# The final store of y split by rows instead of by columns

**Trace summary.** How to read it: one execution, slowest core, us unless ns; L and a number is a source line. 1 busy time by engine, 2 the same in 40 slices (tenths; PEclk the granted TensorE clock), 3 DMA queues, 4 the chain that set the end, 5 groups by cost and what they waited for, 6 DMA issues and landing times.

```text
span 465.6 us, 5978 instructions; the slowest of 8 cores (462.8 to 465.6 us)
## 1 busy us (share of the span) xinstructions
PE 368.5 (79%) x2346; PEld 185.2 (40%) x2346; DVE 62.1 (13%) x199; ACT 68.5 (15%) x187; POOL 15.1 (3%) x26
## 2 busy tenths in 40 slices
PE   0998989999996789988867787666867698666685
PEld 0932325899992343323222222222222432223344
DVE  0300101110158930000000100000000310000000
ACT  1200001200185351111110010000200121010200
POOL 1000000000024400000000000000000000000000
PEclk9999999999997899998998798999998799989999
DMA  7999999999999999999999999999999999999995
GB/s 220 324 342 342 341 345 338 346 341 348 341 345 340 348 336 335 350 343 336 352 342 343 342 350 343 338 350 343 349 346 345 341 343 345 345 334 343 341 330 188
DMA packets 13251, 156.13 MB, mean 335 GB/s; under 512 B 1516, under 2 KB 2668, under 8 KB 3880
## 3 DMA queue, kind: packets, MB, share of 16 engines
q1 hardware_dynamic: 12528, 154.65, 96.8%
q10 hardware_dynamic: 696, 1.11, 0.7%
HBM read 154.85 MB, written 0.91 MB: 334 GB/s over the span
## 4 chain that ended last, share of the span: by engine, by line
DMA 98%; issue 1%; PE 0%; SPq 0%; ACT 0%; DVE 0%; ACTq 0%; DVEq 0%
DMA w_sb<-stream 98%; PE psum L923 0%; SPq L407 0%; SPq L416 0%; ACT w_sb L652 0%; ACT x_room_sb L647 0%; PE psum L934 0%; ACT rms_sb L594 0%; DVE r_sb L1141 0%; SPq L430 0%; DVEq L1140 0%; ACTq L651 0%; ACTq L593 0%; ACTq L646 0%
## 5 line engine op out<-in xcount | busy, mean ns | idle before, releaser
L763 PE MATMUL psum<-w_sb,norm_room_sb 128*64 128x512 f32 (+2 forms) x640 | 143.6, 595 | 39.3 <-DMA w_sb<-stream 33.8
L763 PEld LDWEIGHTS psum<-w_sb,norm_room_sb 128*64 128x64 f32 x640 | 49.3, 146 | 124.6 <-issue 119.8
L763 PE MATMUL psum<-w_sb,hidden_room_sb 128*64 128x512 f32 x176 | 44.5, 645 | 17.8 <-DMA w_sb<-stream 17.7
L708 PE MATMUL psum<-w_sb,norm_room_sb 128*32 128x512 f32 (+1 forms) x576 | 53.5, 522 | 4.3 <-DMA w_sb<-stream 4.2
L735 PE MATMUL psum<-hidden_room_sb,w_sb 128*128 128x96 f32 x352 | 39.7, 275 | 0.0
L735 PEld LDWEIGHTS psum<-hidden_room_sb,w_sb 128*128 128x128 f32 x352 | 39.5, 192 | 0.4 <-issue 0.4
L708 PEld LDWEIGHTS psum<-w_sb,norm_room_sb 128*32 128x32 f32 x576 | 19.8, 110 | 36.6 <-issue 33.5
L763 PEld LDWEIGHTS psum<-w_sb,hidden_room_sb 128*64 128x64 f32 x176 | 14.1, 146 | 45.5 <-issue 45.5
L923 PE MATMUL psum<-w_sb,hidden_room_sb 128*64 128x128 f32 (+2 forms) x182 | 22.6, 378 | 6.5 <-DMA w_sb<-stream 6.5
L1158 DVE SCALAR_TENSOR_TENSOR w_sb<-psum,r_sb,norm_room_sb 128x512 f32<-128x512 f32 (+1 forms) x9 | 6.4, 707 | 156.0 <-PE psum L763 100.5
L683 PE MATMUL psum<-x_room_sb,w_sb 128*128 128x96 f32 x96 | 13.1, 300 | 11.3 <-DVE x_room_sb L983 11.3
(11 more groups left out here) (111 smaller groups left out, 141.6 us busy)
## 6 DMA issues: line engine op xcount, KB each, us to landing
w_sb<-stream SPq DMA_DIRECT2D x70, 2048.0 KB, 12.2
w_sb<-stream SPq DMA_DIRECT2D x3, 1024.0 KB, 9.1
w_sb<-stream SPq DMA_DIRECT2D x2, 768.0 KB, 8.6
w_sb<-stream SPq DMA_DIRECT2D x2, 512.0 KB, 8.8
w_sb<-stream SPq DMA_DIRECT2D x2, 384.0 KB, 8.7
w_sb<-stream SPq DMA_DIRECT2D x4, 128.0 KB, 7.5
x_gains_sb<-x_gains ACTq DMA_DIRECT2D x1, 404.0 KB, 9.7
w_sb<-stream SPq DMA_DIRECT2D x1, 256.0 KB, 7.4
```

What stands on the lines that cost most here:

```text
L708: mm = pe.matmul(psum[s * GROUP:(s + 1) * GROUP, EARLY_BANK[t] + g, 0:2 * width], xn[:, k, g * GROUP:(g + 1) * GROUP], weights(c, at + 2 * ...
L763: mm = pe.matmul(psum[half_rows(h), b, 0:rhs[h].shape[-1]], lhs[h], rhs[h], start=start, stop=stop)
```

**Timings so far.**

| | before |
|---|---|
| time, median of 3 runs | 467.46 us |
| time of the profiled execution | 467.49 us |
| its span, slowest core (core 1) | 465.6 us |
| spans of the 8 cores | 462.8 to 465.6 us |
| PE busy | 368.5 us (79%) |
| DVE busy | 62.1 us (13%) |
| ACT busy | 68.5 us (15%) |
| DMA queue of the stream | 154.65 MB, 96.8% of 16 engines' span |
| mean rate over the span | 335 GB/s |
| `y` stores: SyncE, ScalarE | 160 KB, 96 KB |

**Task.**

```python
for l in range(DEPTH):                       # 2 layers, D_MODEL 1024
    x = x + 0.5 * swiglu(rmsnorm(x, norm_g[l, 0]), ffn_w_in[l, 0], ffn_w_out[l, 0])
    h = rmsnorm(x, norm_g[l, 1])
    # layer 0: gated and depthwise convolutions; layer 1: causal pooling
    x = x + mixer(h)
    x = x + 0.5 * swiglu(rmsnorm(x, norm_g[l, 2]), ffn_w_in[l, 1], ffn_w_out[l, 1])
y = rmsnorm(x, final_norm_g)
```

**Modification.** The last two stores are cut along the partitions. SyncE stores partitions 64 to 127 and ScalarE partitions 0 to 63, each with all 512 columns (2048 bytes of each partition). Since each half holds columns of both scalings, each store waits for both semaphores, `y_first` (ScalarE's scaling) and `y_second` (VectorE's). The scalings stay as they were.

```diff
@@ SyncE
             sp.dma_start(a["new_b"], ext_b[:, :, :]).then_inc(stored, 16)
+            sp.wait_ge(y_first, 1)
             sp.wait_ge(y_second, 1)
-            sp.dma_start(a["y"][:, Y_COLS[1]], y[:, Y_COLS[1]]).then_inc(stored, 16)
+            sp.dma_start(a["y"][half_rows(1)], y[half_rows(1)]).then_inc(stored, 16)
             sp.wait_ge(stored, 16 * 7)
@@ ScalarE
             act.wait_ge(y_first, 1)
-            act.dma_start(a["y"][:, Y_COLS[0]], y[:, Y_COLS[0]]).then_inc(stored, 16)
+            act.wait_ge(y_second, 1)
+            act.dma_start(a["y"][half_rows(0)], y[half_rows(0)]).then_inc(stored, 16)
```

**Estimate beforehand.** The prediction took the weight stream as the bound, with 98% of the span. It summed +0.05 us for the issue and -0.1 to 0 for the packets to practically nothing, and forecast 467.4 us, between 466.8 and 468.0.

**After the run.** About level: a run takes 0.15% more time than it did.

| | before | after |
|---|---|---|
| median time, 22 runs each | 467.68 us (467.03 to 468.62) | 468.49 us (467.56 to 470.11) |
| ratio | | 1.0015 (95% interval 1.0009 to 1.0022) |
| profiled execution: time, span of core 1 | 467.49, 465.6 us | 468.54, 466.6 us |
| spans of the 8 cores | 462.8 to 465.6 us | 464.8 to 466.6 us |
| tail, median of 8 cores | 2.87 us (2.84 to 2.96) | 3.73 us (3.56 to 3.84) |

The change makes the kernel slower by 0.15%, 0.81 us between the medians. The "tail" is read on each core: from the start of ScalarE's last scaling (128x192) to the end of the span. What the cores do before it is the same work in both kernels and drifts by some us from core to core, so the tail shows a sub-microsecond change that a span hides.

What follows compares the result with a forecast made beforehand.

Steps and rivals of the forecast that it cites:

- the sum: Last stores: +0.05 us for the issue, -0.1 to 0 for the packets; nothing beside a limit of 0.93 us (0.2%).
- the issues start up to 0.1 us later: Last stores: SyncE's issue, waiting for ScalarE's scaling too, slips by about 0.05 to 0.1 us.
- filled by bytes already: Final transfer: the same 256 KB runs about 464.0 to 465.05 us at 285 to 384 GB/s, filling all engines.
- fewer, larger packets: Final transfer: 128 data packets instead of 256 save perhaps 0.1 us, an estimate from the spread of rates.
- its 0.5 us: End of the kernel: the completion after the last byte, about 0.5 us, stays.
- the last issue, ScalarE's, sets the end: Last stores: ScalarE's issue, today at 463.28 us, sets the end and stays near 463.3 us.
- one more wait: ScalarE's last store: it waits for a scaling that has long ended and loses at most some 0.02 us.
- The way to the other side: Final stores: 64 rows dealt to fewer of 16 engines, transfer 1.05 to 2.1 us, time 468.5 us; slower had chance 0.04.
- the weight stream: Whole kernel: waits for DMA w_sb<-stream take 98% of the span, and the change touches nothing of that.
- within 0.2%: Whole kernel's time: the change stays within 0.2% of before, given a chance of 0.93.

**Why the prediction was wrong.**

The main cause: cutting y into halves of 64 neighbouring partitions made the final stores slow in two places that nothing hides, as the kernel's last action is to wait for them. The tail, from the start of ScalarE's last scaling to the end of a core's span, took 3.73 us instead of 2.87 us (medians of 8 cores), and the time of the slowest core went from 467.68 to 468.49 us, ratio 1.0015 (1.0009 to 1.0022). The forecast of 467.4 us with a range to 468.0 us was too low. 0.22 us of the miss of 1.09 us is the base itself, whose median moved from 467.46 to 467.68 us with more runs; 0.81 us is the change. Two steps failed: the wait for the first packet was left out of the sum, and the transfer was priced by its bytes and packets alone.

**The issue and what follows it.** The prediction let the issues start up to 0.1 us later and added nothing for their length or for the wait for the first packet. The issues became 0.55 and 0.57 us long instead of 0.33 and 0.36 us, and the first packet came 1.16 us behind SyncE's issue instead of 0.81 us: 0.35 us, the largest term, and it was not in the sum. It belongs to a store of 64 rows in place of 128: it stayed when the rows were every second partition (1.17 us) and when SyncE issued both halves with nobody beside it (1.16 us), and it was gone with one store of 128 rows of 2048 bytes (0.81 us) and with the column parts (0.81 us).

**The transfer.** The prediction held that the engines are "filled by bytes already" and that fewer, larger packets save up to 0.1 us of a transfer that it read as 1.05 us. (On the slowest core the packet records give 0.98 us, and 0.64 us behind it in place of its 0.5 us; neither moves its sum.) With one store of all 128 partitions that is what happened: 0.87 us from first to last packet instead of 0.94 us. With the halves it grew to 1.22 us, since SyncE's packets took 154 to 169 ns by core for 2048 bytes, where the 1280-byte packets before took 57 ns and one store of all partitions took 86 ns for 2048 bytes. The step that failed is to price a transfer by its bytes and its packets alone, whatever partitions it reads. With every second partition read, packets of the same number and size took 85 ns, and 86 ns with main memory still written in the two contiguous halves; with the partitions read in halves and main memory written in every second row they stayed at 168 ns. So the reading side sets it. With both halves on SyncE's queue the transfer was slower still, 1.43 us, and the packets of both halves took 137 to 139 ns on core 1, so it is not one half of the partitions that is slow.

The Trainium skill's page "SBUF — State Buffer", section "Door 1: The DMA port swizzle (why `[64,N]` ≈ `[32,N]`)", says that partitions 64 to 127, like 0 to 63, reach only 8 of the 16 ports that DMA has into SBUF. SyncE's packets agree with it, at 169 ns from neighbouring partitions and 85 ns from every second one; ScalarE's, at 84 ns from neighbouring partitions, do not show it, and the ports themselves are seen in no trace here. The Trainium skill's page "DMA: Bandwidth & Descriptors", section "Rules for kernel authors", advises one transfer of 128 partitions in place of two to disjoint halves, because the halves serialize; here one store of all 128 partitions gave a tail of 2.91 us against 3.73 us, and agrees.

**The waits.** Each store now waits for both scalings. The prediction said that the last issue, ScalarE's, sets the end, and put 0.05 us into its sum. SyncE's issue came 0.12 us later, and ScalarE's 0.06 us later where 0.02 us was forecast for one more wait. With the column parts put back and both waits kept, the tail was 3.07 us, 0.20 us above before, at a ratio of 1.0006 (0.9997 to 1.0016). 0.12 us of it is SyncE's issue: its packets open the transfer and ScalarE's follow, so its delay moves the whole burst. Another 0.07 us came behind the last packet; it is not shown to come from the waits, as one store of all partitions behind the same waits had 0.64 us there, as before. That store also gives the waits' price by itself: issue 0.12 us later, tail 2.91 us.

**The way to the other side.** The prediction named 64 rows dealt to fewer of the 16 engines, with a transfer of 2.1 us and 468.5 us as the time. The time is near by luck, the mechanism is not what happened: each store still ended with 16 signals, slices of the burst show 90% or more of all 16 engines busy, and the transfer grew to 1.22 us only. Half of the loss sat ahead of the first packet, where this rival had nothing.

What the prediction had right: the weight stream still sets the rest of the time (DMA 97% of the chain, 98% before), and the change acts in the last 3 us, whose 0.86 us account for the 0.81 us. That the ratio of 1.0015 is within 0.2% is luck rather than reasoning: the sum had at most 0.05 us in it where 0.81 us came, and the interval reaches 1.0022.

Added up, in medians of 8 cores: 0.12 us for the later issue, 0.35 us for the wait for the first packet, 0.28 us for the transfer and 0.07 us behind it make 0.82 of the 0.86 us. Two things stay open. One is why ScalarE's half, which reads 64 neighbouring partitions too but moves second, took 84 ns a packet, while with both halves on SyncE's queue the two were equally slow. The other is what in the issue of 64 rows takes the longer time: fewer rows alone do not explain it, as the first of the two earlier stores of 11 rows (`old_c`) is issued in 0.31 us on every core of the kernel before.

**What to carry to other kernels.**

Store across all 128 partitions, and if a store must be cut, cut the columns: two halves by partition needed 1.22 us of transfer instead of 0.94 us, and their first packet came 0.35 us later behind the issue. Loads were not tried. Spreading the rows of each half over all partitions gives back the transfer (0.88 us) but not the wait for the first packet. Behind the last computation every 0.1 us of a store is paid in full: look there at the first issue and at the time to the first packet, not only at bytes and the last issue. For a change of some 0.1% read the tail of all cores by its parts; spans differ by 2 to 3 us from core to core and hide it.

**What the runs showed of the hardware.**

- At the end of the kernel, with no earlier transfer in flight, the issue of a store of 64 rows took longer than that of one of 128: 64 rows of 2048 bytes 0.54 to 0.59 us, 128 rows of 2048 bytes 0.33 us, 128 rows of 1280 or 768 bytes 0.33 to 0.38 us. The first packet came 1.16 us behind the one kind and 0.81 us behind the other, whether or not the other queue issued at the same moment.
- A store that reads 64 neighbouring partitions from SyncE's queue took 153 to 169 ns for a packet of 2048 bytes, by core, with another such store on ScalarE's queue, and 137 to 142 ns with both on SyncE's; with each store's rows spread over 128 partitions it was 85 to 87 ns. The store on ScalarE's queue, whose packets came second, took 84 ns even from neighbouring partitions.
- The spread by core follows the core's number: with the halves, cores 0, 2, 4 and 6 took 154 to 155 ns a packet and 1.14 to 1.16 us from first to last packet, cores 1, 3, 5 and 7 took 167 to 169 ns and 1.28 to 1.31 us. Before the change the same two groups took 0.90 to 0.91 us and 0.98 to 0.99 us.
- Of two stores issued at the same moment on two queues, SyncE's packets opened the burst and most of ScalarE's came behind them.
